# A state-space layer moved from the prologue into the FFN of the preceding tile, in chunks of 8 tokens, with unpaced weight casts

**Trace summary.** One profiled execution on the slowest core, in us unless ns is written; L12 is line 12 of the kernel. 1 busy time (PEld: TensorE's weight loads), 2 busy tenths in 40 slices (PEclk: granted clock), 3 DMA queues, 4 the chain that ended last, 5 costly groups with the idle time before them and its releaser, 6 DMA issues.

```text
span 1257.1 us, 21375 instructions; the slowest of 8 cores (1240.4 to 1257.1 us)
## 1 busy us (share of the span) xinstructions
PE 1027.6 (82%) x6399; PEld 565.6 (45%) x6486; DVE 668.0 (53%) x1308; ACT 522.8 (42%) x1099; POOL 235.1 (19%) x199
## 2 busy tenths in 40 slices
PE   2877665193758759999999999999999989789995
PEld 1445433162323325444445444444544458368842
DVE  4894278984334335564555565456555454334433
ACT  4877653085454226441445453063644133222202
POOL 0577385001033010311010121010021101000000
PEclk9898896596757879999999999999999999889998
DMA  8567814998937997994695346484343348134322
GB/s 242 146 130 147 151 36 74 107 179 181 152 68 174 161 178 199 177 183 171 187 272 145 105 134 173 157 244 144 123 131 121 122 164 254 51 118 152 128 92 69
DMA packets 56590, 186.67 MB, mean 148 GB/s; under 512 B 12160, under 2 KB 18464, under 8 KB 55296
## 3 DMA queue, kind: packets, MB, share of 16 engines
q1 hardware_dynamic: 43008, 128.88, 34.8%
q0 software_dynamic: 13472, 56.42, 25.5%
HBM read 204.85 MB, written 37.03 MB: 192 GB/s over the span
## 4 chain that ended last, share of the span: by engine, by line
PE 51%; DVE 8%; ACT 6%; issue 5%; DMA 3%; POOL 2%; DVEq 0%; ACTq 0%; POOLq 0%; SPq 0%
PE ps L2156 15%; PE ps L2117 11%; PE ps L2188 10%; PE ps L2134 4%; PE vv L2000 4%; DMA arena<-wcast 3%; DVE arena L1579 3%; ACT arena L1860 2%; PE ps L2172 2%; POOL arena L1445 2%; DVE arena L1590 1%; ACT arena L1949 1%; PE ps L1990 1%; PE ps L2095 1%; PE vv L2085 1%
## 5 line engine op out<-in xcount | busy, mean ns | idle before, releaser
L2156 PE MATMUL ps<-arena 128*128 128x512 bf16 (+1 forms) x1730 | 313.0, 340 | 2.3 <-ACT arena L1910 0.7
L2156 PEld LDWEIGHTS ps<-arena 128*128 128x128 bf16 x1760 | 170.7, 98 | 132.1 <-issue 4.6
L2117 PE MATMUL ps<-arena 128*128 128x512 bf16 (+1 forms) x792 | 149.6, 345 | 14.7 <-DMA arena<-wcast 6.9
L2188 PE MATMUL ps<-arena 128*128 128x512 bf16 (+1 forms) x626 | 138.1, 379 | 0.6
L1935 ACT ACTIVATE arena<-ps 128x512 f32<-128x512 f32 (+1 forms) x110 | 56.6, 514 | 168.8 <-PE ps L2156 156.8
L1445 POOL TENSOR_TENSOR arena<-arena 128x1024 bf16<-128x1024 f32 x32 | 60.4, 1891 | 308.3 <-DVE arena L1592 308.3
L2117 PEld LDWEIGHTS ps<-arena 128*128 128x128 bf16 x800 | 79.1, 100 | 79.9 <-issue 20.7
L1722 DVE SCALAR_TENSOR_TENSOR arena<-ps,arena 128x512 f32<-128x512 f32 (+1 forms) x92 | 63.6, 691 | 92.7 <-PE ps L2188 73.5
L1694 DVE SCALAR_TENSOR_TENSOR arena<-arena,ps 128x512 f32<-128x512 f32 (+1 forms) x110 | 64.3, 585 | 84.9 <-ACT arena L1935 82.8
L1698 DVE TENSOR_TENSOR arena<-ps,arena 128x512 bf16<-128x512 f32 (+1 forms) x110 | 64.7, 588 | 63.0 <-PE ps L2156 55.0
L2188 PEld LDWEIGHTS ps<-arena 128*128 128x128 bf16 (+1 forms) x638 | 61.7, 97 | 76.3 <-issue 2.1
(11 more groups left out here) (247 smaller groups left out, 1498.1 us busy)
## 6 DMA issues: line engine op xcount, KB each, us to landing
arena<-wcast SPq DMA_DIRECT2D x192, 512.0 KB, 4.7
wcast<-wst POOLq DMA_DIRECT2D x48, 512.0 KB, 14.9
arena<-xo POOLq DMA_DIRECT2D x32, 512.0 KB, 10.8
y<-arena POOLq DMA_DIRECT2D x16, 512.0 KB, 4.6
arena<-xp SPq DMA_DIRECT2D x14, 512.0 KB, 4.8
arena<-xo SPq DMA_DIRECT2D x13, 512.0 KB, 8.2
arena<-w_u SPq DMA_DIRECT2D x1, 2048.0 KB, 13.9
arena<-kd SPq DMA_DIRECT2D x8, 256.0 KB, 12.7
```

The lines of the kernel that those rows point to most:

```text
L2117: ins = e.matmul(ps[:, 0:n], lhsT=w[:, kc, dc], rhs=x[:, kc, c0:c0 + n], start=(kc == 0), stop=(kc == nk - 1))
L2156: ins = e.matmul(ps[:, 0:n], lhsT=w[:, kc, ff * 128:(ff + 1) * 128], rhs=h2T[:, kc, lc:lc + n], start=(kc == 0), stop=(kc == 7))
L2188: ins = e.matmul(ps[0:rows, :], lhsT=hT[:, fgp * 8 + kc, j * 128:j * 128 + rows], rhs=wd[kc // 4][:, kc % 4, :], start=(kc == 0), stop=(kc ...
```

**Starting point.**

| what | value |
|---|---|
| time, median of 3 runs (lowest to highest) | 1255.88 us (1252.79 to 1258.31) |
| profiled execution, slowest core (4): its time is its span | 1257.1 us |
| spans of the 8 cores | 1240.4 to 1257.1 us |
| busy: PE, PEld, DVE, ACT, POOL | 1027.6, 565.6, 668.0, 522.8, 235.1 us |
| DMA moved | 186.67 MB, mean 148 GB/s |

**Computes.**

```python
def s5_branch(u, h0_re, h0_im, ...):          # 32 groups of 16 channels, 64 complex states each
    lb_re, lb_im, bb_re, bb_im = s5_discretize(lam_re, lam_im, log_dt, b_re, b_im)
    bu_re = einsum('gph,btgh->btgp', bb_re, u); bu_im = einsum('gph,btgh->btgp', bb_im, u)
    ...                                        # h0 enters at t = 0
    h = associative_scan(h[t] = lb * h[t-1] + bu[t])          # complex, over positions
    y = Re(C h) + d * u
    z = gelu(y)
    return z * sigmoid(z @ w_glu + b_glu), h_re[:, -1], h_im[:, -1]

def hybrid_layer(x, ...):
    h = rms_norm(x, norm1_g); q, k, v, u, gates = split(h @ w_in)
    attn_out = sliding_window_attention(rope(q), rope(k), v)  # window 128, sinks
    ssm_out = s5_branch(u, ...)
    merged = sigmoid(gates[:D]) * (attn_out @ w_branch_attn) + sigmoid(gates[D:]) * (ssm_out @ w_branch_ssm)
    x = x + merged @ w_out
    h2 = rms_norm(x, norm2_g)
    return x + (silu(h2 @ w_ffn_gate) * (h2 @ w_ffn_up)) @ w_ffn_down
```

**Patch.** The prologue no longer handles the core's own half: its list of steps has 18 instead of 34 projections, no scans and no output for own tokens. The preceding half's end state is a weighted sum over the chunks (part_sum) instead of a scan. The prologue writes the matrices WB, TT and WD to DRAM, in the layout of a weight piece. For each tile of 512 own tokens the second block does u, the state and the output in chunks of 8 tokens (s5_u, s5_uT, s5_v, s5_y, s5_zT, s5_glu and their evictions), for tile 0 between the attention of its blocks, for the tiles 1 to 3 inside F and Dn of the tile ahead. u comes from the transposed x that q, k, v already use. The q/k/v, u and GLU weights and the three matrices come through the ring of weight buffers, for every tile. A cast is issued without waiting for earlier casts. Tokens lie in natural order in the rows of a block.

```diff
-    wst = din("wst", [50, 128, 2048]); ... w_qkv = din("w_qkv", [128, 8, 768])
+    wst = din("wst", [56, 128, 2048]); ...
...
+            if more:
+                for i in range(3):
+                    wtake("qk", ti + 1, i)
             for fg in range(11):
+                if more and fg == 1:
+                    wtake("wu", ti + 1, 0); wtake("wu", ti + 1, 1)
+                if more and fg == 3:
+                    wtake("wb", ti + 1, 0)
+                if more and fg == 8:
+                    wtake("wb", ti + 1, 1)
+                wtake("fg", ti, fg); wtake("fu", ti, fg)
...
+                    if more and (hf, g) == (0, 4):
+                        for hh in range(2):
+                            wtake("tt", ti + 1, hh); wtake("wd", ti + 1, hh)
+                    if more and (hf, g) == (1, 4):
+                        wtake("glu", ti + 1)
...
-        SMP = 33
+        SMP = 17
...
-        order += [("V", 1, 0), ("K", 3), ("V", 1, 1), ("V", 1, 2), ("V", 1, 3)]
-        order += [("Y", 0), ("Y", 1), ("Vs", 0), ("Y", 2), ("Y", 3), ("Ys", 0)]
-        order += [("Z", 0), ("Z", 1), ("G", 0), ("Z", 2), ("G", 1), ("Z", 3), ("G", 2), ("Zs", 0), ("G", 3), ("Gs", 0)]
+        order += [("usT", 0), ("V", 0), ("V", 1), ("B", 3), ("V", 2), ("kv0T", 0), ("K", 0), ("K", 1), ("V", 3), ("K", 2), ("Vs", 0), ("K", 3)]
...
-        def paced_casts(e, n):
-            if n % 4 == 0:
-                e.wait_ge(S["cast%d" % (n // 4 - 1)], 64)
-            cast(e, n); cast(e, n + 1)
...
-            for n in range(20, 24):
+            for n in range(24, 32):
                 cast(e, n)
...
-            for n in range(28, 40, 2):
-                paced_casts(e, n)
+            for n in range(36, 48, 2):
+                cast(e, n); cast(e, n + 1)
...
+            def s5_rotate(t, q):                          # DVE
+                did(e.tensor_tensor(out=v2[0], in0=ps[:, :, 0, :], in1=ur, op=ALU.mult), "rot2")
...
+            def s5_scan(h, im):                           # DVE, 128x512
+                did(e.tensor_tensor_scan(out=G2 if im else G1, data0=e_tab, data1=src, initial=0.0, op0=ALU.mult, op1=ALU.add), "scan2")
...
+                        if ft == 7:
+                            first = s5_half(ti + 1, 0)
+                        if ft == 17:
+                            second[0] = s5_half(ti + 1, 1)
...
+            def s5_u(t, i):                               # PE
+                at = actT[:, :, 0:512].rearrange("p k (c s) -> p k s c", s=8)
+                for o in range(2):
+                    for kc in range(8):
+                        for m in range(2):
+                            ins = e.matmul(ps[64 * m:64 * m + 64, 256 * o:256 * o + 256], lhsT=at[:, kc, 1 + 2 * i - o], rhs=w[m][:, kc, :], start=(kc == 0), stop=(kc == 7), tile_position=(0, 64 * m))
+            def s5_v(t, q):                               # 16 matmuls, 64 rows x 64 columns each
...
+            def s5_y(t, hh):                              # 48 matmuls of 128 columns
...
+            def s5_zT(t, hh):                             # 8 transposes of 128x128 f32
...
+            def s5_glu(t):                                # 16 matmuls of 512 columns
...
+                    if ti < 3:
+                        if ft in (2, 3):
+                            s5_u(ti + 1, 2 * ft - 4)
+                            s5_u(ti + 1, 2 * ft - 3)
+                        elif ft == 4:
+                            s5_uT(ti + 1, 0)
+                            s5_uT(ti + 1, 1)
+                        elif ft in (7, 17):
+                            for q in (0, 1) if ft == 7 else (2, 3):
+                                s5_v(ti + 1, q)
...
+                        if ti < 3:
+                            if (hf, fgp) == (0, 1):
+                                s5_y(ti + 1, 0)
+                                s5_y(ti + 1, 1)
+                            elif (hf, fgp) == (1, 0):
+                                s5_zT(ti + 1, 0)
+                                s5_zT(ti + 1, 1)
+                            elif (hf, fgp) == (1, 1):
+                                s5_glu(ti + 1)
...
-            e.wait_ge(S["wqk_in"], 16)
...
+            for i in range(4):
+                s5_u(0, i)
...
+                if j in (0, 2):
+                    s5_v(0, j)
+                    s5_v(0, j + 1)
                 p_turn(j)
                 weighted(j)
...
+            s5_y(0, 0)
+            s5_y(0, 1)
+            s5_zT(0, 0)
+            s5_zT(0, 1)
+            s5_glu(0)
             for ti in range(4):
                 M(ti)
```

More of the change, by code:

```diff
@@ L162, in build, with whome, wtake @@
         wfree = {}
-        def wtake(key):
+        home = {}
+        def whome(*name):
+            home[name] = len(home)
+        for i in range(3):
+            whome("qk", i)
+        whome("wu", 0); whome("wu", 1); whome("glu")
+        for dg in range(4):
+            whome("g1", dg); whome("g2", dg); whome("b", dg)
+        for hf in range(2):
+            whome("o", hf, 0); whome("o", hf, 1)
+        for fg in range(11):
+            whome("fg", fg); whome("fu", fg)
+        for hf in range(2):
+            for g in range(6):
+                whome("fd", hf, g)
+        NCAST = len(home)
+        assert NCAST == 56
+        whome("wb", 0); whome("wb", 1); whome("tt", 0); whome("wd", 0); whome("tt", 1); whome("wd", 1)
+        def wtake(*key):
             n = len(wslot)
@@ new lines, in build @@
+        UTR = carve([128, 16, 64]); UTI = carve([128, 16, 64])
+        Rtab = carve([128, 16, 64])
+        CARR = carve([128, 16]); CARI = carve([128, 16]); R8 = carve([128, 16])
+        kR = carve([128, 16]); kI = carve([128, 16])
+        AHEAD = apos["o"]
+        mkn = carve([128, 256], BF16); mk0 = carve([128, 256], BF16)
+        smask = carve([128, 16]); sk8 = carve([128, 8]); sk8s = carve([128, 1])
+        xs_f = [carve([128, D]) for _ in range(4)]
+        apos["o"] = 0
+        WB = carve([128, 2, 16, 2, 128], BF16)
@@ L336, in build @@
             elif step[0] == "kv0T":
-                bank.take("kv0T", 2)
-            elif step[0] in ("uTp", "uTo"):
+                bank.take("kv0T", 6)
+            elif step[0] == "uTp":
                 bank.take(step, 6 + step[1] % 2)
@@ L350, in build @@
             elif step[0] == "Vs":
[L351 to L354, removed]
+                bank.take("Vs", 7)
             elif step[0] == "Ys":
@@ L357, in build @@
                 bank.take(("ys", 1), 5)
[L358 to L363, removed]
             elif step[0] == "Zs":
-                bank.take("zs", 0)
+                bank.take("zs", 6)
             elif step[0] == "Gs":
-                bank.take("gs", 4)
+                bank.take("gs", 7)
         def x_src(x):
@@ new lines, in carry_in @@
+            def carry_in():
+                sr = SR.rearrange("p (m s) -> p m s", s=4); si = SI.rearrange("p (m s) -> p m s", s=4)
+                e.wait_ge(S["rot"], count["rot"])
+                sc(e.tensor_copy(out=CARR, in_=sr[:, :, 0]), "carry")
+                sc(e.tensor_copy(out=CARI, in_=si[:, :, 0]), "carry")
+                for s in range(1, 4):
+                    tt(k1, CARR, LQR, ALU.mult, "carry"); tt(k2, CARI, LQI, ALU.mult, "carry")
+                    tt(k1, k1, k2, ALU.subtract, "carry")
+                    tt(k2, CARR, LQI, ALU.mult, "carry"); tt(k3, CARI, LQR, ALU.mult, "carry")
+                    tt(k2, k2, k3, ALU.add, "carry")
+                    tt(CARR, k1, sr[:, :, s], ALU.add, "carry")
+                    tt(CARI, k2, si[:, :, s], ALU.add, "carry")
@@ L735, in ssm_dve @@
[L735 to L748 removed]
+            weights(4)
@@ L762, in ssm_dve @@
-            scan_unit(0, 3)
-            scan_unit(1, 0)
-            scan_unit(1, 1)
-            scan_unit(1, 2)
-            scan_unit(1, 3)
-            sample_state()
-            z_copy(0)
-            for r in range(ROUTES):
-                if r + 1 < ROUTES:
-                    z_copy(r + 1)
-                glu_out(r)
+                root_inverse(x)
+                if x == 9:
+                    weights(8)
+                elif x == 10:
+                    weights(16)
+                elif x == 11:
+                    phasor(1); phasor(2)
+                elif x == 12:
+                    phasor(4); phasor(8)
+                elif x == 13:
+                    phasor(16)
+                elif x == 14:
+                    phasor(32)
+                elif x == 15:
+                    decay_table()
@@ L1230, in build @@
         PTs = carve([128, 2, 8, 128], BF16)
-        th = [carve([128, 512]) for _ in range(2)]; tg = carve([128, 512])
-        sg1 = carve([128, 512]); sg2 = carve([128, 512])
+        th = [carve([128, 512]) for _ in range(2)]
+        sg1, sg2 = th
+        at_tg = apos["o"]
+        tg = carve([128, 512])
+        end_tg = apos["o"]
+        apos["o"] = at_tg
+        sqj = carve([128, D], BF16)
+        assert apos["o"] == end_tg
```

(111 more changed lines are left out.)

882 lines of the change are left out of this document (441 added, 441 removed).

**Forecast.** The matmul engine was taken to set the end from the first FFN on; before it, prologue, first attention and a wait for cast weights. 1256 - 75 (earlier tile 0) - 10 (weight wait) + 75 (tiles) = 1246 us, range 1212 to 1284.

**Effect.** Change in run time: +12.3%.

| | before | after |
|---|---|---|
| time, median | 1257.65 us (5 runs) | 1410.8 us (5 runs) |
| ratio | | 1.1227, 95% interval 1.12 to 1.1254 |
| profiled execution, span of the slowest core | 1257.1 us | 1411.2 us |
| second block starts / M of tile 0 / first FFN matmul | 299.6 / 389 / 486 us | 261 / 403 / 516 us |
| from the first FFN matmul to the end | 771 us | 895 us |

A forecast was written before the change was run, and what follows sets the result against it.

The forecast's parts named there:

- a gain of 85: Start before the first FFN: tile 0 about 75 us earlier, plus 10 us gained on the wait for a weight.
- The prologue: 120 us less forecast: Prologue up to the first attention: fewer projection steps take off 80 us, what follows shrinks from 101 to 60.
- Removing 16 of 34 projection steps: Prologue: 34 steps ran from 27 to 198 us, about 5 us each, so 16 fewer take off 80.
- the tail after the projections: End of the prologue: 101 us of scans, outputs and GLU become partial sums, kernels K and sample output, put at 60.
- The first attention: 45 us more forecast: First attention, with tile 0's state-space work: u and transposes 10 us, vector work 20, serial output string 15; grows by 45.
- The wait for weights: 10 us less forecast: Wait of 34 us for a weight at 421 us: casts issued earlier, DMA packed tighter, 10 us gained.
- The tiles: 25 us each forecast: FFN of tiles 0 to 2: new matmuls on the busy engine, 22 us a tile, 25 with bubbles, 75 in all.
- Its largest term: Tile matmuls in the FFN: 128 half-width matmuls of 256 columns, put at 8 us a tile.
- that rival: FFN tiles: half-width matmuls don't overlap, vector engine delays matmul engine; 35 to 38 us a tile, 1280 us; slower 0.34.

**Why the prediction was wrong.**

The forecast was 1246 us, with slower by over 0.5% at 0.34; the kernel took 1410.8 us. The main cause of the slowdown is the state-space work that now sits in F and Dn of three tiles: with it left out the kernel took 1287.3 us, 123 of the 153 us. The other 31 us are lost at the start, where a gain of 85 was forecast, because the shorter start no longer hides the weight casts. The larger error of the forecast is there: 116 us of 165. Point by point:

**The prologue: 120 us less forecast, 39 measured.** Removing 16 of 34 projection steps was to take off 80 us, and what follows them was to shrink from 101 to 60, so that the prologue ended at about 180 us; it ended at 261. The projections came near: they now start at 25 us and the last one at 128, where it was 198, so 70 us went. Their line after the change:

```profile
L868 PE MATMUL ps<-arena x144: 272/379/635, 25.1 to 128.1; 128*128 128x512 bf16 x128, 128*128 128x256 bf16 x8, 128*16 128x512 bf16 x8
```

The step that failed is the tail after the projections, put at 60 us without a working: it took 133. In the shorter prologue 18 casts were issued between 142 and 181 us. Two stores of 120 KB, issued at 177 us, took 61 us (median) to land, and the matmul engine sat idle for 69 us, at a granted clock of 0.50. With no casts at all the same stores took 10.9 us and the prologue ended at 204, so 57 of the missing 81 us are the casts. The rest was mis-sized without them: the tail still took 78 us then, and GpSimd, which builds the matrices, was busy 39 of its first 45 us. The Trainium skill, DMA: Bandwidth & Descriptors, "Queues, rings and completion order", says that each DMA engine takes turns between the queue rows that have work, a packet at a time. The trace does not show the turns; it shows that the small stores, on another queue than the casts, took 61 us beside them and 10.9 without.

**The first attention: 45 us more forecast, 52 measured.** It took 142 us for 90, and without casts 135, so the estimate of the state-space work of tile 0 held, and the casts are the other 8. The piece of 42 us on the chain of waits, a small store behind casts, was nearly all covered by other work. The matmul engine stood idle for 7.8 us at its end, and with the state-space work of tiles 1 to 3, or its vector half alone, left out M of tile 0 began at the same time (404 and 403 us) without that piece on the chain.

**The wait for weights: 10 us less forecast, 17 more measured.** The 34 us of the forecast were a piece of the chain of waits that ends the run. The matmul engine's own idle time for cast weights was 19.4 us in the kernel before, and it is 37.1 now; from M of tile 0 (its gates and merge) to the first FFN matmul it took 97 us and now 113. The lines of before (engine, line, releaser: us in total, times, longest):

```profile
PE ps L2134 <- DMA arena<-wcast: 12.5, 1, 12.5
...
PE ps L2117 <- DMA arena<-wcast: 6.9, 1, 6.9
```

The casts were issued earlier, but twelve more were issued 25 us ahead of M, and its weights took 46 us (median) to land beside them. With the pacing put back that idle time was 23.1 us and the kernel took 1403.5 us, 7 less, so the pacing is a small part. Without casts the same stretch took 74 us in the changed kernel and 76 in the one before.

All the casts together cost the changed kernel 102 us (1309.2 without them) and the kernel before 40 (1219.7 for 1259.6): the long prologue had hidden more of them. With no casts in either kernel the changed one reaches its first FFN 37 us ahead (413 for 450 us); with them it is 31 behind. So the casts are 68 of the 116 us that the forecast missed at the start, and the other 48 would be missing without them too, most of it in the prologue, which is then 82 us shorter and not 120. Two later places for 18 of the casts gave no gain. Held back until the K matrix had come back from DRAM, they made it 1441.7 us, and moved to the second block, which then started 54 us earlier, 1442.9. To issue them earlier, in the first 150 us where the DMA engines were at about half their time, was not tried.

**The tiles: 25 us each forecast, 41 measured (124 in three, where 75 was said).** The sum had only matmuls in it, at 22 us and 3 of bubbles a tile. That part came near: with the vector engine's half of the recurrence left out, a tile costs 21 us more than without any state-space work, where 25 was said. Its largest term, 8 us for the input projection u, was measured at 8.1, but by luck: the prologue's matmuls of 128 columns at 44 ns each, scaled to 256 columns, give 11. The step that failed is that the vector half was put at nothing: it costs 60 us in three tiles (1351.0 us without it). The forecast saw the vector engine "over half busy" and named its delay as the way to end slower, at 35 to 38 us a tile and 1280 us, but kept it out of the sum. Half of that rival came true: the half-width matmuls did overlap, and the vector engine did hold the matmul engine up. That its 35 to 38 us lie near the 41 measured is in part luck, as they count matmuls that do not overlap. It missed the time because it left the gain at the start in.

How the vector half costs 20 us a tile shows in the timeline of F of tile 1 after the change (start, length, engine, line; in brackets the idle time before it and what ended it):

```profile
811.52 0.42 DVE L1561 TENSOR_TENSOR arena<-arena 128x256 f32<-128x256 f32 x1
811.80 1.90 POOL L1360 TENSOR_TENSOR arena<-arena 128x1024 bf16<-128x1024 f32 x1 [19.74 <-DVE arena L1509]
811.86 2.12 DVE L1562 TENSOR_TENSOR arena<-arena 128x256 f32<-128x256 f32 x1
...
814.15 0.42 DVE L1553 TENSOR_TENSOR arena<-ps,arena 128x256 f32<-128x256 f32 x1 [0.17 <-DVE arena L1562]
...
815.15 0.41 DVE L1556 TENSOR_TENSOR arena<-ps,arena 128x256 f32<-128x256 f32 x1
...
815.71 3.57 PE L2319 MATMUL ps<-arena 128*128 128x512 bf16 x8 [3.83 <-DVE arena L1556]
```

Line 1562, a subtraction, takes 2.12 us where its twin of the same shape took 0.42, beside a GpSimd multiply of 1.90 us that began 0.06 us earlier. The four products (the rotate) that read the second V result, the inputs of the recurrence that the matmul engine left in a PSUM bank, start only after it, the matmul engine needs that bank and sits idle for 3.83 us, and its next eight matmuls take 3.57 us, twice the 1.8 that eight take at full clock. Against the run without the vector half F has 12.6 us more idle time and 6.3 us more busy time for the same matmuls, at a granted clock of 0.94 for 1.00. Together they are the 19 us by which F is longer. With the second V group issued one step later the wait for the rotate fell from 8.6 to 3.0 us in this tile, the clock rose to 0.97 and the kernel took 1396.7 us, 14 less.

How much of the vector half's 20 us is its plain length and how much the collisions with GpSimd was not measured apart.

**What to carry to other kernels.**

Work moved out of a latency-bound prologue into a stage where one engine is 97% busy (F before the change) was paid there in full, and the other engines' share of it must be in the sum too: here the matmuls were half of the price and the vector work the other half. When a start is shortened that shares the DMA engines with a fixed amount of background traffic, first ask when that traffic is done; it does not shrink with the start, and the two ways tried of issuing it later only moved the wait. To price such traffic, leave it out of both kernels. A long transfer on the chain of waits is not yet idle time: the piece of 42 us here was worth 8, and the 34 us of before were 19 of idle time. Where an engine works in order, a result that it has to read from PSUM should be produced when its order reaches it, not a step earlier: that one move gave 14 us.

**What the runs showed of the hardware.**

- A vector subtraction of 128x256 with both inputs in SBUF took 2.12 us for 0.42 beside a GpSimd multiply that had begun 0.06 us earlier, and a vector multiply of 128x512 took 2.38 for 0.68 beside one that had begun 0.5 us earlier. The Trainium skill, SBUF — State Buffer, "Who interferes with whom", says that a vector instruction with two SBUF inputs contends with a GpSimd instruction that reads SBUF; the trace agrees, with the vector instruction ending 0.3 and 0.55 us after the GpSimd one.
- A copy on the scalar engine that writes 128x512 bf16 with eight elements from one to the next took 2.7 us, and the vector engine's f32 twin, which halves the values, 1.09, where copies of the same size elsewhere in the kernel take 0.6 and 0.68 (instructions of line 1932, after: ns min/median/max):

```profile
L1932 ACT ACTIVATE arena<-vv x16: 2443/2790/2802, 388.1 to 1167.5; 128x512 bf16<-128x512 f32 x16
```

- SyncE took 94.5 us to issue 16 transfers of 64 KB beside 18 queued casts, and 11.5 in the changed kernel, where the casts' queue took 4.3% of the DMA engines' time just before (238 to 243 us). The block that held them ended 90 us after the last cast was issued.
- Half-width matmuls on two column groups did overlap: 128 of 256 columns took 8.1 us in a tile, 63 ns each, where 24 of full width and 256 columns took 2.62 us, 109 ns each.
- An idle stretch of 3.83 us of the matmul engine inside an otherwise full stage was followed by matmuls at 1.2 GHz for about 5.5 us (one of 512 columns every 0.43 us), and then again at 2.4. A stretch of 84 us with 3 us of matmuls in it ran at a clock of 0.50 throughout.
